# More constant products in the waits of TensorE, and another order of rounds for the recurrent tiles, in a two-block transformer kernel

## The chip, the cores and the metric

The kernel runs on one core of one Trainium2 chip. The metric is device time in microseconds from the first to the last instruction of the program with what lies around it, as the median of several executions. The five engines are TensorE (PE, with its weight loads shown apart as PEld), VectorE (DVE), ScalarE (ACT), GpSimd (POOL) and SyncE (SP, which issues most transfers).

## What is computed

Two layer stacks run one after the other on a sequence of 512 rows of 1024 numbers, in float32. Each stack has two layers. The first stack is attention of four kinds and a gated feed-forward block. Each layer of the second stack is a feed-forward block, a mixer, and a second feed-forward block. The change lies in that mixer, which joins three things:

```
p = rms_norm(x, mix_norm[l]) @ w_in[l]
pa, pb, pc = split_cols(p, GROUP_SPLITS)
ya = dsa_attention(pa, ...)            # picks 256 keys per query, then softmax attention, 8 heads
yb, v_first = rwkv7_time_mix(pb, ...)  # recurrence, 4 heads of 64
yc = gated_deltanet(pc, ...)           # recurrence, 4 heads of 64
x = x + jnp.concatenate([ya, yb, yc], axis=-1) @ w_out[l]
```

Both recurrences carry a 64 x 64 state for each head along the sequence. The kernel does both in chunks of 64 rows: inside a chunk a triangular system is solved, and only the state passes from chunk to chunk. At the end of `rwkv7_time_mix` and `gated_deltanet` each head's output is normalized, scaled and gated.

## The kernel before

The rows are cut in four tiles of 128. For the mixer each engine has its own program, written by the same Python generators, so that all engines step through the work in the same rounds. Within an engine the instructions run in the order in which the rounds wrote them; semaphores join the engines.

First come 32 attention units, named `("dsa", head, tile)`: tile 0 for eight heads, then tiles 3, 2 and 1. A unit forms scores on PE, takes the exponential on ACT, transposes it on PE (line 1077) and multiplies it by the values (L1088). Beside the units run the selection of keys on DVE and the last projections. `WAITS` (L745) says how many constant products `keep_warm` (L750) puts on PE ahead of a unit's transposes: 128 x 384 matmuls of constants into the bank that is about to be overwritten (L755).

After the units only the recurrent tiles are left. A tile (`rec_tile`, one version for each engine) goes through four parts:

- **prepared** (ends with `MADE`): lift, scale and decay. On PE transposes and products (L1484 to L1586), on ACT exponentials of the summed decays (L3248 to L3257), on DVE the scaled keys and queries. `KBn` (DVE L2536), `Qh` (L2543 and L2544, which wait for the exponential of L3250), `gcs` (L2546, a copy out of PSUM that waits for the last exponential, L3257), a reduction (L2548) and `KBx` (L2550 and L2552) follow each other there. On POOL `BT` (L3511, L3512) and, once `KBx` is there, `K2` and `K3` (L3514, L3515).
- **solved** (ends with `SOLVED`): five levels k. PE forms y (L1600), ACT copies it (L3306), PE forms d and dt (L1600 again), and DVE copies the wanted parts into the solution, D(k) (L2615) and Dt(k) (L2621). The next level's y waits for D(k).
- **passed** (ends with `PASSED`): the state goes through the tile's two chunks (PE L1666 to L1695, DVE L2640 and L2643), and the tile's output is formed (PE L1709 to L1725).
- **old**: the output's **additions** on DVE (L2658, twice), its **sums** (L2659 to L2664), the power -1/2 of the sums on POOL (L3556), then the scaling that waits for it (L2667) and gain, bonus and gate (L2669 to L2675).

`tile_rounds` sets the order. In a round of the later stage the tile that is being solved (j) makes a step, then the tile that is being prepared (j+1), then the old one (j-1), and then the one being prepared a second step. A solved tile's step on DVE is empty in every other round. With j = 1 and 2 there are three tiles at work, with j = 3 there is none left to prepare.

Of the kernel before, what the change touches and what calls it, by code (L numbers as in the profile page):

```python
# [201 lines left out]
class Book:  # L202
# [12 lines left out]
    def at(self, *key):  # L215

        if self.writing:
            return self.value[key]
        return self.value.get(key, ("", 0, "", 0))
# [193 lines left out]
def until(g, mark):  # L413
    return next(g, "end") is mark


def tile_rounds(tiles, clear):


    while not until(tiles[0], MADE):  # L420
        yield
    for j in range(4):
        solved, passed, made = False, j == 0, j == 3
        while not (solved and passed and made):
            if not solved:
                solved = until(tiles[j], SOLVED)
            if clear:
                made = made or until(tiles[j + 1], MADE)
            if not passed:
                passed = until(tiles[j - 1], PASSED)  # L430
                yield
                continue
            if j:
                next(tiles[j - 1], None)
            if clear:
                made = made or until(tiles[j + 1], MADE)
            yield
    while not until(tiles[3], PASSED):
        yield
    for _ in tiles[3]:  # L440
        yield


def build_program(nc, A, out, dbg):
    ctx = ExitStack()
    with ctx:
# [195 lines left out]
        def v4(ap):  # L642
            return ap.rearrange("p (h n) -> p h n", h=4)
# [78 lines left out]
        def tensor_program(pe):  # L722
# [7 lines left out]
            def bank(key, till, hold=False, of=None):  # L730
# [5 lines left out]
                if hold:  # L736
# [6 lines left out]


            WAITS = {("ln1", 0): (0, 10, 12), ("ln1", 1): (0, 10, 12), ("ln2", 0): (0, 0, 10),  # L745
                     ("rms", 0, 0): (20, 24, 0), ("dsa", 0, 3): 6, ("dsa", 5, 3): 9, ("dsa", 0, 2): 8,
                     ("dsa", 3, 2): 9, ("dsa", 1, 2): 4,
                     ("dsa", 5, 2): 8, ("dsa", 6, 2): 5}
            mm = partial(pe.matmul, skip_group_check=True)
            tr = partial(pe.transpose, identity=ident)  # L750
# [685 lines left out]
            def rec_tile(l, j, stock):  # L1436
                def get():
                    return stock.get()[0]
# [3 lines left out]
                def K(*k):  # L1442
                    return ("rec",) + k + (l, j)
# [160 lines left out]
                for k in range(1, 6):  # L1604
                    Yk = get()
                    for g in range(2):
                        b, free = bank(K("y", k, g), K("Y", k, g))
                        pe.wait_ge(*free)
                        pe.wait_ge(*at(*K("D", k - 1, g)))
                        each(b, g, N, Dm).then_inc(*S("y", k, g))  # L1610
                    if j == 3 and k == 4:
                        for q in ("dve", "act"):
                            pe.wait_ge(*at("dsa over", l, q))
                        to_T(("out", l), mx, lambda i, c: ("rec", "mixed", l, i), (0,))
                    yield
                    b, free = bank(K("d", k), K("D", k, 1), of=K("y", k, 0))
                    pe.wait_ge(*free)
                    pe.wait_ge(*at(*K("Dt", k - 1)))
                    for g in range(2):
                        pe.wait_ge(*at(*K("Y", k, g)))  # L1620
                        ins = each(b, g, Dt, Yk, 256 * g)
                    ins.then_inc(*S("d", k))
                    if k < 5:
                        b, free = bank(K("dt", k), K("Dt", k), of=K("y", k, 1))
                        pe.wait_ge(*free)
                        for g in range(2):
                            ins = each(b, g, Yk, Dt, 256 * g)
                        ins.then_inc(*S("dt", k))
                    if j == 3 and k == 4:
                        to_T(("out", l), mx, lambda i, c: ("rec", "mixed", l, i), (1,))  # L1630
                    stock.put(pe, l, Yk)
                    yield
# [95 lines left out]
                stock.put(pe, l, *RW, PN, Dm, X, WT, K2, F1, F3)  # L1728
                yield PASSED
                tmp = get()  # L1730
                yield
                yield
                stock.put(pe, l, Y, tmp, tmp2, VV, K3)
# [45 lines left out]
        def vector_program(v):  # L1779
# [10 lines left out]
            def step(ins, *key):  # L1790

                ins.then_inc(*v.sig(*(key or ("step",))))
                v.wait_ge(*v.own())
# [680 lines left out]
            def rec_tile(l, j, stock):  # L2474
# [180 lines left out]
                for par in range(2):  # L2655
                    yp = Y.rearrange("p (q r n) -> p q r n", q=4, r=2)[:, :, par, :]
                    v.wait_ge(*at(*K("o", par)))
                    step(tt(yp, yp, v4(psum_of(*K("o", par))[:, 0:256]), ALU.add), *K("Yo", par))  # L2658
                step(red(s1[:, 0:4], h64(yr, 4), op=ALU.add))  # L2659
                step(stt(h64(yr, 4), bc(s1[:, 0:4].unsqueeze(2), [P, 4, 64]), -1.0 / 64, h64(yr, 4), ALU.mult, ALU.add))  # L2660
                step(tt(tmp, Y, Y, ALU.mult))
# [77 lines left out]
        def scalar_program(s):  # L2739
# [467 lines left out]
            def rec_tile(l, j, stock):  # L3207
# [128 lines left out]
                tmp = get()  # L3336
                yield
                yield
                stock.put(s, l, Y, tmp, tmp2, VV, K3)

            def row_vectors(l):
# [85 lines left out]
        def pool_program(g):  # L3427
# [42 lines left out]
            def rec_tile(l, j, stock):  # L3470
                def K(*k):
                    return ("rec",) + k + (l, j)

                def S(*k):
                    return g.sig("rec", *k, l, j)

                def get():
                    buf, keys = stock.get()
                    for k in keys:
                        g.wait_ge(*at(*k))  # L3480
                    return buf

                RK, VV, QK, LW, UA, K3 = (get() for _ in range(6))
                yield
                KB, BK, tmp = get(), get(), get()
                yield
                yield
                yield
                nn = sml(j)
                g.wait_ge(*at(*K("nn")))  # L3490
                tt(nn[:, 0:12], nn[:, 0:12], half[:, 0:12], ALU.pow).then_inc(*S("nroot"))
                yield
                E1, E3X, E4 = get(), get(), get()
                stock.put(g, l, LW)
                r_, k_ = RK[:, 0:256], RK[:, 256:512]
                g.wait_ge(*at("pb2", l))
                g.wait_ge(*at(*K("v")))
                tt(tmp[:, 0:256], r_, k_, ALU.mult).then_inc(*S("rk0"))
                g.wait_ge(*g.own())
                tt(tmp[:, 0:256], tmp[:, 0:256], rows["r_k"], ALU.mult).then_inc(*S("rk"))  # L3500
                yield
                Qh, K2, BT = get(), get(), get()
                stock.put(g, l, UA)
                yield
                yield
                stock.put(g, l, tmp)
                F4, F3 = get(), get()
                g.wait_ge(*at(*K("DC")))
                g.wait_ge(*at(*K("BKg")))
                g.wait_ge(*at(*K("KBn")))  # L3510
                tt(BT[:, 0:256], BK[:, 0:256], E3X[:, 0:256], ALU.mult)  # L3511
                tt(BT[:, 256:512], k_, E3X[:, 0:256], ALU.mult).then_inc(*S("BT"))  # L3512
                g.wait_ge(*at(*K("KBx")))
                tt(K2, BK, E4, ALU.mult)  # L3514
                tt(K3[:, 0:256], k_, E4[:, 0:256], ALU.mult).then_inc(*S("K3"))  # L3515
                yield
                yield
                yield
                stock.put(g, l, E1, E3X, E4, BK, RK)
                F1, F2 = get(), get()  # L3520
                yield
                stock.put(g, l, QK, BT, Qh)
                yield
                DTN = get()
                RW = [get(), get()]
                yield
                yield
                N = get()
                yield
                yield  # L3530
                stock.put(g, l, F2)
                PN, Dm, Dt = get(), get(), get()
                yield MADE
                stock.put(g, l, DTN, F4)
                yield
                for k in range(1, 6):
                    Yk = get()
                    yield
                    stock.put(g, l, Yk)
                    yield  # L3540
                stock.put(g, l, Dt, N)
                yield SOLVED
                X, WT, tmp2 = get(), get(), get()
                yield
                stock.put(g, l, KB)
                yield
                yield
                yield
                Y = get()
                stock.put(g, l, *RW, PN, Dm, X, WT, K2, F1, F3)  # L3550
                yield PASSED
                tmp = get()
                s2 = sml(20 + j)
                yield
                g.wait_ge(*at(*K("s2")))
                tt(s2[:, 0:8], s2[:, 0:8], half[:, 0:8], ALU.pow).then_inc(*S("sroot"))  # L3556
                yield
                stock.put(g, l, Y, tmp, tmp2, VV, K3)

# [229 lines left out]
```

## Time and profile before

| | us |
|---|---|
| median of 3 executions | 3717.22 (3716.35 to 3720.41) |
| the profiled execution, its own time | 3723.15 |
| its span, first to last instruction | 3721.4 |
| PE busy | 3607.0 (97%) |
| DVE busy | 1972.5 (53%) |
| POOL busy | 1622.9 (44%) |
| ACT busy | 1502.8 (40%) |
| mean granted clock of TensorE | 0.989 |

Busy shares are means over stages that differ. The tiles' stage of the first layer lies at about 1988 to 2142 us of the span, that of the second at about 3158 to 3320 us. A granted clock of 1 is 2.4 GHz, of 0.5 it is 1.2 GHz. In a timeline the number in brackets is the time for which the engine stood idle before the row, and what ended it.

### The profile page before, as it was taken

The page shows a single profiled execution, that of the slowest core. Times are in us where ns is not written, and L with a number is a line of the kernel's source. Part 1 is how long each engine was busy: PE and PEld are TensorE (multiplying, and loading weights), DVE is VectorE, ACT ScalarE, POOL GpSimd, SP SyncE. Part 2 cuts the span into 40 slices and gives each one's busy share as a digit, 9 for nine tenths or more (in the row PEclk, how much of TensorE's full clock was granted, in tenths as well). Part 3 has the DMA queues.
Part 4 walks back from the last instruction along what each step waited for, and adds up shares of the span by engine and source line. Part 5 has one row for each costly group of instructions (what it writes and reads, how often), then busy time and mean ns, then how long its engine had stood idle before and what let it go on. Part 6 is the DMA issues. An engine that isn't in the chain of part 4 may idle for free.

```text
span 3721.4 us, 55653 instructions
## 1 busy us (share of the span) xinstructions
PE 3607.0 (97%) x23048; PEld 2992.8 (80%) x23048; DVE 1972.5 (53%) x3453; ACT 1502.8 (40%) x2665; POOL 1622.9 (44%) x883
## 2 busy tenths in 40 slices
PE   9999999999899999999999899999999999889999
PEld 8878888888788888888767788888888866788887
DVE  2356554344645544553677745544652496765552
ACT  3444333434433343333555343334333455424332
POOL 3114566421266635664322145664665322225664
PEclk9999999999999999999999999999999999999999
DMA  4103332311243224322210034323332220012332
GB/s 129 40 29 99 111 102 68 91 49 35 69 138 100 68 95 134 100 68 89 70 44 2 3 125 120 102 68 110 102 102 85 78 63 18 3 42 86 102 102 96
DMA packets 393404, 291.93 MB, mean 78 GB/s; under 512 B 17056, under 2 KB 355904, under 8 KB 393152
## 3 DMA queue, kind: packets, MB, share of 16 engines
q1 hardware_dynamic: 387728, 284.49, 25.0%
q10 hardware_dynamic: 5136, 2.70, 0.4%
q8 instruction: 182, 2.98, 0.3%
q0 software_dynamic: 288, 1.18, 0.1%
q14 instruction: 70, 0.57, 0.0%
HBM read 286.24 MB, written 2.10 MB: 77 GB/s over the span
## 4 chain that ended last, share of the span: by engine, by line
PE 83%; DVE 10%; ACT 4%; issue 1%; POOL 1%; ACTq 0%; DMA 0%; DVEq 0%; SPq 0%; POOLq 0%
PE ps L811 13%; PE ps L812 13%; PE ps L813 13%; PE ps L1040 4%; PE ps L1041 4%; PE ps L1042 4%; PE ps L943 3%; PE ps L940 3%; PE ps L942 3%; PE ps L1068 2%; PE ps L1600 2%; PE ps L1088 2%; PE ps L1077 1%; PE ps L1150 1%; PE ps L838 1%
## 5 line engine op out<-in xcount | busy, mean ns | idle before, releaser
L3449 POOL TENSOR_TENSOR wl<-wraw,wh 128x1024 fp32r<-128x1024 f32 (+1 forms) x424 | 1025.9, 2425 | 1558.5 <-ACT wh L2768 1555.0
L811 PE MATMUL ps<-x_T,wh 128*128 128x512 f32 (+1 forms) x2224 | 850.3, 382 | 0.0
L812 PE MATMUL ps<-x_T,wh 128*128 128x512 f32 (+1 forms) x2224 | 849.0, 382 | 0.0
L813 PE MATMUL ps<-x_T,wl 128*128 128x512 f32 (+1 forms) x2224 | 848.9, 382 | 0.0
L2768 ACT ACTIVATE wh<-wraw 128x1024 fp32r<-128x1024 f32 (+1 forms) x424 | 446.0, 1053 | 764.3 <-PE ps L813 490.9
L811 PEld LDWEIGHTS ps<-x_T,wh 128*128 128x128 f32 x2224 | 418.6, 188 | 81.2 <-issue 0.5
L813 PEld LDWEIGHTS ps<-x_T,wl 128*128 128x128 f32 x2224 | 418.5, 188 | 80.8
L812 PEld LDWEIGHTS ps<-x_T,wh 128*128 128x128 f32 x2224 | 418.5, 188 | 80.3 <-issue 0.5
L2046 DVE TENSOR_TENSOR scr<-scr,ps 128x512 f32<-128x512 f32 x132 | 90.6, 687 | 467.1 <-ACT scr L2923 467.1
L1040 PE MATMUL ps<-wh,h_T 128*128 128x512 f32 x672 | 262.4, 390 | 0.7 <-issue 0.4
L1041 PE MATMUL ps<-wl,h_T 128*128 128x512 f32 x672 | 261.5, 389 | 0.0
L1042 PE MATMUL ps<-wh,h_T 128*128 128x512 f32 x672 | 261.5, 389 | 0.0
L3445 POOL TENSOR_TENSOR wl<-arena,wh 128x512 fp32r<-128x512 f32 x126 | 187.2, 1489 | 122.4 <-ACT wh L2765 122.3
L2092 DVE SCALAR_TENSOR_TENSOR x_tm<-ps,x_tm 128x512 f32<-128x512 f32 x224 | 154.9, 692 | 157.6 <-PE ps L943 78.3
L3445 POOL TENSOR_TENSOR wl<-mix,wh 128x512 fp32r<-128x512 f32 x150 | 212.1, 1427 | 8.2 <-ACT wh L2765 8.2
L2053 DVE TENSOR_TENSOR scr<-scr,ps 128x512 f32<-128x512 f32 x96 | 65.9, 686 | 217.1 <-PE ps L813 216.5
L1040 PEld LDWEIGHTS ps<-wh,h_T 128*128 128x128 f32 x672 | 126.1, 188 | 30.7 <-POOL wl L3445 2.6
L1042 PEld LDWEIGHTS ps<-wh,h_T 128*128 128x128 f32 x672 | 126.1, 188 | 26.3
L1041 PEld LDWEIGHTS ps<-wl,h_T 128*128 128x128 f32 x672 | 126.1, 188 | 25.7
L2765 ACT ACTIVATE wh<-mix 128x512 fp32r<-128x512 f32 x150 | 91.8, 624 | 125.3 <-PE ps L813 47.8
L940 PE MATMUL ps<-wh,h_T 128*128 128x512 f32 x352 | 138.0, 392 | 0.0
L943 PE MATMUL ps<-wh,h_T 128*128 128x512 f32 x352 | 137.2, 390 | 0.0
(782 smaller groups left out, 6872.4 us busy)
## 6 DMA issues: line engine op xcount, KB each, us to landing
wraw<-in_ffn_w_gate_dram SPq DMA_DIRECT2D x88, 512.0 KB, 3.9
wraw<-in_ffn_w_up_dram SPq DMA_DIRECT2D x88, 512.0 KB, 3.9
wraw<-in_w_in_dram SPq DMA_DIRECT2D x82, 512.0 KB, 3.8
wraw<-in_w_gate_dram SPq DMA_DIRECT2D x44, 512.0 KB, 3.9
wraw<-in_w_up_dram SPq DMA_DIRECT2D x44, 512.0 KB, 3.9
mix<-in_ffn_w_down_dram SPq DMA_DIRECT2D x20, 1024.0 KB, 6.8
arena<-in_ffn_w_down_dram SPq DMA_DIRECT2D x12, 1024.0 KB, 6.3
wraw<-in_ffn_w_down_dram SPq DMA_DIRECT2D x24, 512.0 KB, 3.7
```

The costliest lines, as they stand in the source:

```text
L811: mm(b[:, t0:t1], wh[:, k, :], xTh[:, k, t0:t1], k == 0, False)
L812: mm(b[:, t0:t1], wh[:, k, :], xTl[:, k, t0:t1], False, False)
L813: ins = mm(b[:, t0:t1], wl[:, k, :], xTh[:, k, t0:t1], False, k == 7)
L940: mm(o, lh(k, j), wh[:, q, :], k == 0, False)
L943: ins = mm(o, ll(k, j), wh[:, q, :], False, k == K - 1 and not apart)
L1040: mm(b[:, :], hF[:, q, 0, m, t], wh[:, u, :], first and q == 0, False)
L1041: mm(b[:, :], hF[:, q, 0, m, t], wl[:, u, :], False, False)
L1042: ins = mm(b[:, :], hF[:, q, 1, m, t], wh[:, u, :], False, q == pairs - 1)
L2092: return stt(xs, b[:, :], -0.5 if minus else 0.5, xs, ALU.mult, ALU.add)
L2768: copy(hl_of(w)[0], raw_of(w)).then_inc(*s.sig("w", "hi", w))
L3445: tt(wl[:, u, :], fast_src(prod, q), wh[:, u, :].bitcast(F32), ALU.subtract).then_inc(*g.sig("w", "lo", w, u))
L3449: tt(wl, raw_of(w), wh.bitcast(F32), ALU.subtract).then_inc(*g.sig("w", "lo", w))
```

## The change

It has three parts.

1. **Constant products.** `WAITS` gets 5 products for the unit (4, 0) and 4 for (6, 0), and 13 instead of 9 for (5, 3) and 21 instead of 9 for (3, 2). In the solving of the last tile (j = 3), before the first level's y, 12 products stand (`keep_warm` in the loop of levels). Each of these places is passed once in each of the two layers.
2. **Order of a round.** The second step of the tile being prepared goes ahead of the old tile's step.
3. **Old tiles' sums.** One more `yield` on each engine: the sums come one round later than the additions. POOL's power and the last steps move with them.

```diff
@@ tile_rounds
+            if clear:
+                made = made or until(tiles[j + 1], MADE)
             if j:
                 next(tiles[j - 1], None)
-            if clear:
-                made = made or until(tiles[j + 1], MADE)
             yield
@@ WAITS
-                     ("rms", 0, 0): (20, 24, 0), ("dsa", 0, 3): 6, ("dsa", 5, 3): 9, ("dsa", 0, 2): 8,
-                     ("dsa", 3, 2): 9, ("dsa", 1, 2): 4,
+                     ("rms", 0, 0): (20, 24, 0), ("dsa", 4, 0): 5, ("dsa", 6, 0): 4, ("dsa", 0, 3): 6, ("dsa", 5, 3): 13, ("dsa", 0, 2): 8,
+                     ("dsa", 3, 2): 21, ("dsa", 1, 2): 4,
                      ("dsa", 5, 2): 8, ("dsa", 6, 2): 5}
@@ rec_tile of TensorE, levels of the solve
                         pe.wait_ge(*free)
+                        keep_warm(b, 12 if j == 3 and k == 1 and not g else 0)
                         pe.wait_ge(*at(*K("D", k - 1, g)))
@@ rec_tile of VectorE, after PASSED
                     step(tt(yp, yp, v4(psum_of(*K("o", par))[:, 0:256]), ALU.add), *K("Yo", par))
+                yield
                 step(red(s1[:, 0:4], h64(yr, 4), op=ALU.add))
@@ rec_tile of TensorE and of ScalarE, after PASSED
                 yield
                 yield
+                yield
                 stock.put(pe, l, Y, tmp, tmp2, VV, K3)
@@ rec_tile of GpSimd, after PASSED
                 tt(s2[:, 0:8], s2[:, 0:8], half[:, 0:8], ALU.pow).then_inc(*S("sroot"))
                 yield
+                yield
                 stock.put(g, l, Y, tmp, tmp2, VV, K3)
```

On PE and ACT nothing but the products moves. On DVE and POOL the order changes while j is 1, 2 and 3, in the same way in both layers. In the changed file the lines stand lower: DVE's by 2 up to the additions and by 3 from the sums on, POOL's by 4.

DVE, first layer, j = 1, before: the old tile's additions and sums (L2658 to L2664), then `Qh`, `gcs` and the reduction of the tile being prepared (L2543 to L2548), then D(k) (L2615).

```order
L2658 TENSOR_TENSOR wraw<-wraw,ps 128x4x64 x2
L2659 TENSOR_REDUCE small<-wraw 128x4
L2660 SCALAR_TENSOR_TENSOR wraw<-small,wraw 128x256
L2661 TENSOR_TENSOR wraw<-wraw 128x512
L2662 TENSOR_REDUCE small<-wraw 128x8
L2663 TENSOR_SCALAR small<-small 128x4
L2664 TENSOR_SCALAR small<-small 128x4
L2543 TENSOR_TENSOR wraw<-arena,spare 128x256
L2544 TENSOR_TENSOR wraw<-scr,spare 128x256
L2546 COPY small<-ps 128x4
L2548 TENSOR_REDUCE small<-scr 128x4
L2615 COPY_PREDICATED scr<-cr,ps 128x512
```

After D(k) and Dt(k) come `KBx` (L2550, L2552), then the old tile's L2667 to L2675, and only then D(k+1).

The same place after the change; L2545 to L2550 (before: L2543 to L2548) stand right ahead of these rows.

```order
L2660 TENSOR_TENSOR wraw<-wraw,ps 128x4x64 x2
L2617 COPY_PREDICATED scr<-cr,ps 128x512
L2623 COPY_PREDICATED arena<-cr,ps 128x512
L2552 TENSOR_TENSOR arena<-arena 128x256
L2554 TENSOR_TENSOR arena<-arena,spare 128x256
L2662 TENSOR_REDUCE small<-wraw 128x4
L2663 SCALAR_TENSOR_TENSOR wraw<-small,wraw 128x256
L2664 TENSOR_TENSOR spare<-wraw 128x512
L2665 TENSOR_REDUCE small<-spare 128x8
L2666 TENSOR_SCALAR small<-small 128x4
L2667 TENSOR_SCALAR small<-small 128x4
L2670 TENSOR_TENSOR wraw<-wraw,small 128x512
```

The sums now follow D(k) and `KBx`, and the scaling that needs POOL's power of them (now L2670) stands directly behind them. D(k+1) comes next, and the rest of the old tile's steps behind it.

DVE, first layer, j = 3 (nothing is prepared any more), before: sums, D(k), scaling, rest, D(k+1).

```order
L2664 TENSOR_SCALAR small<-small 128x4
L2615 COPY_PREDICATED spare<-cr,ps 128x512
L2621 COPY_PREDICATED arena<-cr,ps 128x512
L2667 TENSOR_TENSOR arena<-arena,small 128x512
L2669 TENSOR_TENSOR arena<-arena,pbuf 128x256
L2670 TENSOR_TENSOR arena<-arena 128x256
L2672 TENSOR_TENSOR mix<-arena,scr 128x256
L2673 TENSOR_TENSOR arena<-arena,pbuf 128x256
L2675 TENSOR_TENSOR mix<-arena 128x256
L2615 COPY_PREDICATED spare<-cr,ps 128x512
```

And after: D(k) has gone ahead of the sums; the rows here begin with the last of the sums.

```order
L2667 TENSOR_SCALAR small<-small 128x4
L2670 TENSOR_TENSOR spare<-spare,small 128x512
L2617 COPY_PREDICATED spare<-cr,ps 128x512
L2623 COPY_PREDICATED wraw<-cr,ps 128x512
L2672 TENSOR_TENSOR spare<-spare,pbuf 128x256
L2673 TENSOR_TENSOR spare<-spare,scr 128x256
L2675 TENSOR_TENSOR mix<-spare,scr 128x256
L2676 TENSOR_TENSOR spare<-spare,pbuf 128x256
L2678 TENSOR_TENSOR mix<-spare,arena 128x256
L1819 TENSOR_TENSOR h_T<-ps,h_T 128x512 x2
```

Sums, scaling and D(k+1) follow each other without anything between, and the rest of the old tile's steps now stands between D(k+1) and the last level's D(5), which comes behind L1819.

## Rows read from the trace of the kernel before

**Rows 1.** The page: busy time, share of the span and instructions of each engine.

```profile
PE 3607.0 (97%) x23048; PEld 2992.8 (80%) x23048; DVE 1972.5 (53%) x3453; ACT 1502.8 (40%) x2665; POOL 1622.9 (44%) x883
```

**Rows 2.** Chain of waits, first layer, j = 1: start us, us, what.

```profile
2055.43 0.74 DVE scr L2615
```

**Rows 3.** Timeline of DVE, j = 1: start us, us, engine, line, op, tiles, shapes, [idle before].

```profile
2043.29 0.42 DVE L2536 TENSOR_TENSOR arena<-scr,arena 128x256 f32<-128x256 f32 x1
...
2048.62 0.72 DVE L2615 COPY_PREDICATED scr<-cr,ps 128x512 f32<-128x512 int32 x1
...
2050.18 0.96 DVE L2552 TENSOR_TENSOR arena<-arena,spare 128x256 f32<-128x256 f32 x1
...
2051.90 1.37 DVE L2669 TENSOR_TENSOR wraw<-wraw,pbuf 128x256 f32<-128x256 f32 x1
2053.31 0.83 DVE L2670 TENSOR_TENSOR wraw<-wraw,arena 128x256 f32<-128x256 f32 x1
...
2055.43 0.73 DVE L2615 COPY_PREDICATED scr<-cr,ps 128x512 f32<-128x512 int32 x1
...
2058.28 0.69 DVE L2577 TENSOR_TENSOR spare<-ps,cr 128x512 f32<-128x512 f32 x1 [0.55 <-PE ps L1561]
2059.71 0.75 DVE L2615 COPY_PREDICATED scr<-cr,ps 128x512 f32<-128x512 int32 x1 [0.73 <-PE ps L1600]
```

**Rows 4.** Timeline of PE, the two waits of that stretch.

```profile
2048.19 0.33 PE L1515 MATMUL ps<-cr,scr 128*128 128x128 f32 x1 [1.48 <-DVE small L2546]
...
2049.49 1.97 PE L1600 MATMUL ps<-scr,spare 64*64 64x64 f32 x32 [0.64 <-DVE scr L2615]
```

**Rows 5.** Timeline of ACT, the exponentials that `Qh` and `gcs` wait for.

```profile
2044.88 0.41 ACT L3250 ACTIVATE arena<-ps 128x256 f32<-128x256 f32 x1
...
2045.98 0.26 ACT L3257 ACTIVATE small<-ps 128x4 f32<-128x4 f32 x1
```

**Rows 6.** Timeline of POOL in the stretch of rows 3.

```profile
2051.22 1.77 POOL L3514 TENSOR_TENSOR spare<-spare,wraw 128x512 f32<-128x512 f32 x1 [0.36 <-DVE arena L2552]
2052.95 0.91 POOL L3515 TENSOR_TENSOR scr<-arena,wraw 128x256 f32<-128x256 f32 x1
```

**Rows 7.** Timeline of DVE, j = 3.

```profile
2116.12 0.88 DVE L2658 TENSOR_TENSOR arena<-arena,ps 128x256 f32<-128x256 f32 x2 [1.52 <-ACT arena L3333]
...
2119.47 0.16 DVE L2664 TENSOR_SCALAR small<-small 128x4 f32<-128x4 f32 x1
...
2121.47 0.69 DVE L2667 TENSOR_TENSOR arena<-arena,small 128x512 f32<-128x512 f32 x1 [0.47 <-POOL small L3556]
2122.19 0.42 DVE L2669 TENSOR_TENSOR arena<-arena,pbuf 128x256 f32<-128x256 f32 x1
...
2128.01 0.72 DVE L2615 COPY_PREDICATED spare<-cr,ps 128x512 f32<-128x512 int32 x1 [1.13 <-PE ps L1600]
```

**Rows 8.** Timeline of POOL, j = 3: the power of the sums.

```profile
2119.80 1.64 POOL L3556 TENSOR_TENSOR small<-small 128x8 f32<-128x8 f32 x1 [27.40 <-DVE small L2664]
```

**Rows 9.** Timeline of PE, j = 3: d, then the next level's y.

```profile
2116.93 1.15 PE L1600 MATMUL ps<-spare,arena 64*64 64x64 f32 x32
...
2120.45 1.15 PE L1600 MATMUL ps<-spare 64*64 64x64 f32 x32 [1.43 <-DVE spare L2615]
```

**Rows 10.** Timeline of PE, the first level's y of the last tile.

```profile
2103.08 1.19 PE L1600 MATMUL ps<-spare 64*64 64x64 f32 x32 [2.60 <-DVE spare L2601]
```

**Rows 11.** Windows after it: busy PE, PEld, DVE, ACT, POOL, granted clock, DMA.

```profile
2103.00:2109.00 6.00, 5.82 (x140) 5.71 (x142) 3.18 (x8) 1.14 (x3) 0.00 (x0) 0.72 0.02 5
3281.00:3287.00 6.00, 5.87 (x148) 5.76 (x145) 2.84 (x7) 0.90 (x3) 0.00 (x0) 0.72 0.01 3
```

**Rows 12.** Timeline of PE: constant products, and transposes of units (4, 0), (3, 2).

```profile
2013.80 1.21 PE L755 MATMUL ps<-cr 128*128 128x384 f32 x6
...
1870.42 0.33 PE L1077 MATMUL ps<-cr,scr 128*128 128x128 f32 x1 [0.83 <-ACT scr L3171]
1957.70 0.44 PE L1077 MATMUL ps<-cr,scr 128*128 128x128 f32 x2 [2.17 <-ACT scr L3171]
```

More of the change, by code:

```diff
@@ L3556, in rec_tile @@
                 tt(s2[:, 0:8], s2[:, 0:8], half[:, 0:8], ALU.pow).then_inc(*S("sroot"))
+                yield
                 yield
```

## The prediction

> **What bounds the kernel now.** The page comes first [rows 1]: PE is busy for 97% of the span, DVE for 53%. That mean hides the one place that the change reorders, so the timeline of the recurrent tiles is read next, engine by engine, from one tile's `KBn` to the last level of the tile being solved. In the first layer with j = 1, DVE goes from the end of L2536 at 2043.71 to the start of the third L2615, D(5), at 2059.71: 16.00 us, in which it stood idle only twice, 0.55 and 0.73 us, both times for PE [rows 3]. So DVE bounds this stretch. The chain of waits agrees: it runs through D(k+1) on DVE, 0.74 us of L2615 [rows 2]. PE waits there 1.48 and 0.64 us [rows 4], but as the one who follows. With j = 3 it is mixed: DVE goes from 2117.00 (end of the additions, L2658) to D(5) at 2128.01, 11.01 us, with 0.47 us idle for POOL and 1.13 us for PE [rows 7]. Each of these stretches occurs twice for each layer (j = 1, 2) or once (j = 3), so there are four of the first kind and two of the second; the second layer has the same row pattern.
>
> **The order of rounds, j = 1.** The sum is a budget of DVE's time between the two ends named above. The work itself is the same; what changes is where DVE stands still.
>
> 1. Idle time for PE, 0.55 + 0.73 = 1.28 us, can go, since D(k) comes earlier and with it all of PE's part: -1.28.
> 2. `Qh` now comes directly behind `KBn`, at 2043.71. It waits for L3250 on ACT, which ends at 2045.29, and `gcs` for L3257, which ends at 2046.24 [rows 5]. ACT's order is not touched. Before, the old tile's additions and sums lay in that time. From the ACT-to-DVE hand-over of some 0.1 us: 1.67 us for `Qh`, and about 0.2 us more at `gcs`, since the two operations of `Qh` fill most of the second wait. Together +1.86.
> 3. Behind the last sum, L2664, now comes L2667, which waits for POOL's power of that sum. With j = 3 this can be read already: L2664 ends at 2119.63, the power runs for 1.64 us from 2119.80, and L2667 starts at 2121.47, 1.84 us after the sum [rows 7, 8]; two copies then lay between, and DVE was idle for only 0.47 of it. After the change nothing lies between, and D(k+1) is queued behind the wait: +1.84. POOL itself is free by then, because L3514 and L3515 follow `KBx`, ahead of the sums' end.
> 4. In this stretch DVE is slowed beside POOL. L2552, L2669 and L2670 took 0.96, 1.37 and 0.83 us [rows 3] where the same form takes 0.42 [L2669 in rows 7], 1.9 us too much, and each ended shortly after an operation of POOL did [rows 6]. After the change L2669 to L2675 run when POOL has only the power to do, so these 1.9 us go. In their place L2660 and L2661 lie beside L3514 and L3515. Whether these are slowed no row shows: at best 0, at worst the same 1.9. I take 1.0: L3514 starts right behind `KBx`, one short reduction ahead of L2660, and holds for about 1.1 us of its own; the two DVE operations then alternate with L3515. Net -0.9, between -1.9 and 0.
>
> Sum: -1.28 + 1.86 + 1.84 - 0.9 = +1.5 us, between +0.5 and +2.4. The four places give +6.0, between +2.0 and +9.6.
>
> The SBUF — State Buffer page of the Trainium skill (section "SBUF: two separate sides") says that DVE and GpSimd share a port pair under an exclusive lock, which a DVE operation with two SBUF operands takes and for which the later one waits in full. L2660 and L2661 are of that kind. By that rule the low end of item 4 is out of reach; the three stretched rows agree with it. Without it the total below would come out 4 us lower.
>
> A delay of D(5) passes on whole: with j = 1 and 2 DVE then has work without a break up to L2601, for which PE waits 2.60 us [rows 10].
>
> **The order with j = 3.** D(k) now follows the additions. d starts at 2116.93 and takes 1.15 us [rows 9], so D(k) waits until about 2118.2, 1.2 us, and Dt(k) 0.3 us more for the product behind it. PE then need not wait 1.43 us for y [rows 9]. But the sums follow, then the 1.84 us for POOL, in front of D(k+1), and the rest of the old tile's steps moves between D(k+1) and D(5). Budget: 11.01 - 0.47 - 1.13 + 1.2 + 0.3 + 1.84 = 12.75 us, +1.75. So the 1.43 us that PE gains are given back two levels later. Twice: +3.5.
>
> **The clock.** With j = 1 D(k) comes near 2048.6 instead of 2049.3, and PE does y, d, dt and the transposes in about 5 us, while D(k+1) ends only near 2056.8. PE then stands idle for about 3 us. A wait of 2.60 us [rows 10] was followed by 6 us at a mean granted clock of 0.72 [rows 11], that is (1 - 0.72) x 6 = 1.7 us of lost work. The clock changes between 2.4 and 1.2 GHz; L1600 with 32 records took 1.97 us at the lower level [rows 4] against 1.15 [rows 9]. Half of the 1.7 us falls into time in which DVE is late anyway. So 0 to 0.85 us for each place, 0.3 taken: +1.2 for four.
>
> **The products.** Six took 1.21 us [rows 12], at most 0.20 each. In the units they stand in waits for the exponential: 5 in 0.83 us, 12 in 2.17 us [rows 12], with two further places alike. They fill these waits nearly to the end. Cost: 0, at worst 1.0 us in all for the two layers. They win nothing there: none of these four waits is followed by a lower clock in this trace. The 12 in front of the last tile's first y, at most 2.4 us, fit in its wait of 2.60 us [rows 10]. There the clock fell in both layers, 1.7 us of work each [rows 11], and PE was the one waited for (DVE busy 3.18 of 6 us). If the products keep it up, that is worth at most 1.7 us, less where something else is late; 1.3 taken. Twice: -2.6, between -3.4 and 0.
>
> **Sum.** +6.0 + 3.5 + 1.2 - 2.6 = +8.1 us. The profiled execution (3723.15 us, span 3721.4) would become 3731.3. It lies 5.9 us above the median of the runs, 3717.22, so the measured median becomes 3725.3. With all low ends 2.0 + 3.5 + 0 - 3.4 = +2.1, 3719.3; with all high ends 9.6 + 3.5 + 3.4 + 1.0 = +17.5, 3734.7.
>
> **Rivals.**
> - *Faster: the waits of PE go and nothing replaces them.* This holds if `Qh` does not wait for ACT and POOL's power is hidden. Then DVE loses all its idle time, 4 x 1.28 + 2 x 1.6 = 8.3 us, and with the products' 2.6 us the time is 3706.3. For it: PE's 1.48, 0.64 and 1.43 us are real waits for DVE. Against it: ACT's ends at 2045.29 and 2046.24 and the 1.84 us of POOL, which the new order puts on DVE uncovered. It decides if either of the two is under 0.5 us.
> - *No change.* The order's cost is at its low end because DVE is not slowed beside POOL any more, and the products give all they can: 3717 to 3720. The waits then only change hands.
> - *Slower still: the clock.* The idle 3 us of PE bring the lower level in all four places and in the critical part, and the products don't hold it in the last tile: about 3734. It decides if the stretches after D(k+1) run at 0.72 or less.
> - *The products spill,* because the exponentials come before they end: 0.2 us for each place in excess, under 1 us in all; it changes no sign.
>
> **How the numbers follow.** A difference under 0.2% (7.4 us, so 3709.8 to 3724.6) can't be told from no change here. The forecast's mechanism gets 0.62; its central value lies just beyond that line, so 0.38 of it are slower and 0.24 within. Rival one 0.16, all faster; no change 0.11; the clock 0.11, slower. Faster 0.16, same 0.35, slower 0.49. The range leaves out most of rival one's lower half and the last of the clock's upper end: 3708 to 3734.
>
> **What would show it.** Right: in DVE's timeline with j = 1 an idle 1.6 us or so ahead of `Qh`, ended by ACT, and 1.8 us ahead of the scaling (now L2670), ended by POOL, in six places; PE's wait for `gcs` gone, but a wait of about 3 us for D(k+1) in its place; D(5) 1.5 us later after `KBn` than before; the windows behind the last tile's first y at a clock of 1. Wrong: no idle time of DVE in either place, or D(5) at the same distance or nearer to `KBn`.

## The result, and the profile after

The changed kernel takes 3728.87 us (median of 11 executions, 3724.93 to 3735.1), the kernel before 3717.99 in the same comparison (11 executions). The ratio is 1.0028, 95% interval 1.0021 to 1.0036: about 10.9 us slower. 3725.3 had been predicted, slower as the likeliest sign; the time lies inside the range. The profiled execution of after took 3735.1 us, its span is 3733.3 us, at a mean granted clock of 0.987; it is the longest of the eleven, 6.2 us above their median, and every row of after below is from it.

The page's busy time (as rows 1): PE has 74 instructions more, and DVE and POOL do the same work as before.

```profile
PE 3623.1 (97%) x23122; PEld 3009.5 (81%) x23122; DVE 1969.2 (53%) x3453; ACT 1502.7 (40%) x2665; POOL 1620.0 (43%) x883
```

DVE's timeline with j = 1 answers to [rows 3]: start us, us, engine, line, op, tiles, shapes, [idle before].

```profile
2041.81 0.42 DVE L2538 TENSOR_TENSOR arena<-scr,arena 128x256 f32<-128x256 f32 x1
2043.93 0.43 DVE L2545 TENSOR_TENSOR wraw<-arena,spare 128x256 f32<-128x256 f32 x1 [1.70 <-ACT arena L3253]
...
2046.35 0.72 DVE L2617 COPY_PREDICATED scr<-cr,ps 128x512 f32<-128x512 int32 x1
...
2048.81 1.15 DVE L2663 SCALAR_TENSOR_TENSOR wraw<-small,wraw 128x256 f32<-128x256 f32 x1
2049.99 1.10 DVE L2664 TENSOR_TENSOR spare<-wraw 128x512 f32<-128x512 f32 x1
...
2053.91 0.69 DVE L2670 TENSOR_TENSOR wraw<-wraw,small 128x512 f32<-128x512 f32 x1 [1.82 <-POOL small L3560]
2054.63 0.72 DVE L2617 COPY_PREDICATED scr<-cr,ps 128x512 f32<-128x512 int32 x1
...
2061.73 0.75 DVE L2617 COPY_PREDICATED scr<-cr,ps 128x512 f32<-128x512 int32 x1 [1.90 <-PE ps L1600]
```

Both waits that the prediction put on DVE are there: 1.70 us for ACT ahead of `Qh`, 1.82 us for POOL ahead of the scaling. D(5), the last row, starts 19.50 us after the end of `KBn` (L2538) instead of 16.00; 1.90 us of that DVE stood idle for PE.

PE in the same stretch (as rows 4): the wait for `gcs` is gone, the wait for D(k+1) is 3.11 us, and the y behind it takes 1.86 us, at the lower clock (29 records take 1.08 us at the upper one).

```profile
2047.22 1.15 PE L1600 MATMUL ps<-scr,spare 64*64 64x64 f32 x32 [1.56 <-DVE scr L2617]
2055.41 1.86 PE L1600 MATMUL ps<-scr,spare 64*64 64x64 f32 x29 [3.11 <-DVE scr L2617]
```

POOL (as rows 6): `K2`, beside which L2663 and L2664 are slow, and the power, for which DVE waits.

```profile
2048.40 1.28 POOL L3518 TENSOR_TENSOR wraw<-spare,wraw 128x512 f32<-128x512 f32 x1 [1.68 <-DVE arena L2554]
...
2052.17 1.64 POOL L3560 TENSOR_TENSOR small<-small 128x8 f32<-128x8 f32 x1 [1.62 <-DVE small L2667]
```

DVE with j = 3 (as rows 7): the additions, D(k), the end of the sums, the scaling and D(5).

```profile
2119.03 0.87 DVE L2660 TENSOR_TENSOR spare<-spare,ps 128x256 f32<-128x256 f32 x2 [1.58 <-ACT spare L3336]
2121.04 0.73 DVE L2617 COPY_PREDICATED spare<-cr,ps 128x512 f32<-128x512 int32 x1 [1.14 <-PE ps L1600]
...
2127.38 0.69 DVE L2670 TENSOR_TENSOR spare<-spare,small 128x512 f32<-128x512 f32 x1 [2.26 <-POOL small L3560]
...
2132.69 0.71 DVE L2617 COPY_PREDICATED spare<-cr,ps 128x512 f32<-128x512 int32 x1
```

From the additions' end (2119.90) to D(5) it is 12.79 us, before 11.01; in the second layer 12.43.

Windows of after (as rows 11): us, busy PE, PEld, DVE, ACT, POOL, granted clock, DMA. Behind the last tile's first y the clock is now 1.00 in both layers, but further on in the same tile of the first layer it is 0.54 for 11 us.

```profile
2107.20:2113.20 6.00, 5.77 (x189) 5.66 (x190) 4.34 (x10) 1.15 (x3) 0.00 (x0) 1.00 0.01 3
2129.00:2140.00 11.00, 9.56 (x161) 8.82 (x162) 6.95 (x15) 2.90 (x7) 0.00 (x0) 0.54 0.01 3
3288.50:3294.50 6.00, 5.58 (x176) 5.30 (x177) 4.34 (x11) 1.15 (x3) 0.00 (x0) 1.00 0.01 3
```

Windows by tile, j = 1, 2, 3 in the first layer, each from its D(0) to the next. After:

```profile
2023.86:2065.91 42.05, 35.65 (x834) 32.07 (x832) 30.90 (x69) 19.32 (x47) 8.93 (x8) 0.92 0.01 3
2065.91:2106.64 40.73, 34.68 (x831) 31.54 (x832) 30.79 (x69) 15.42 (x40) 8.93 (x8) 0.96 0.01 3
2106.64:2149.64 43.00, 37.02 (x907) 34.54 (x906) 24.54 (x52) 10.73 (x25) 1.64 (x1) 0.81 0.01 3
```

The kernel before with the products alone (e1_products, below), as the measure of an undelayed tile:

```profile
2025.26:2063.78 38.52, 33.06 (x834) 29.27 (x832) 31.57 (x70) 19.48 (x47) 9.79 (x8) 1.00 0.01 3
2063.78:2102.31 38.53, 34.85 (x831) 31.25 (x832) 31.58 (x69) 15.55 (x40) 9.80 (x8) 0.96 0.01 3
2102.31:2140.10 37.79, 32.64 (x908) 30.54 (x906) 24.38 (x51) 10.57 (x25) 1.64 (x1) 0.95 0.01 3
```

So each tile lost 2.2 to 5.2 us, and in each the granted clock is no higher than in the other kernel. These are two single executions: over both layers the tiles' windows differ by 20.6 us, the medians of the two kernels, each against its own kernel before, only by 12.2. The trace of after lies 6.2 us above its median and that of e1_products 2.0 below, so the windows show more than the median execution lost. How much is order and how much is clock was the question for the experiments.

### The profile page after: what moved, and what is told of

Same layout as the page of the kernel before. It is cut to its first block, busy times and chain, and to the rows that moved or that the text cites. A ratio compares the mean times of both kernels' runs of the same rounds, so it can differ in the third digit from the quotient of the medians.

```text
span 3733.3 us, 55793 instructions
## 1 busy us (share of the span) xinstructions
PE 3623.1 (97%) x23122; PEld 3009.5 (81%) x23122; DVE 1969.2 (53%) x3453; ACT 1502.7 (40%) x2665; POOL 1620.0 (43%) x883
## 4 chain that ended last, share of the span: by engine, by line
PE 83%; DVE 10%; ACT 4%; issue 1%; POOL 1%; DMA 0%; ACTq 0%; DVEq 0%; SPq 0%; POOLq 0%
PE ps L811 13%; PE ps L812 13%; PE ps L813 13%; PE ps L1040 4%; PE ps L1041 4%; PE ps L1042 4%; PE ps L943 3%; PE ps L940 3%; PE ps L942 3%; PE ps L1068 2%; PE ps L1600 2%; PE ps L1088 2%; PE ps L1077 1%; PE ps L1150 1%; PE ps L838 1%
```

## Experiments

Each edit is against the kernel before, unless it says otherwise. "Products" are the change's first part as a whole, "swap" its second, "later sums" its third.

**The three parts apart.** e1_products (cut to the entries that change):

```diff
+("dsa", 4, 0): 5, ("dsa", 6, 0): 4, ("dsa", 5, 3): 13, ("dsa", 3, 2): 21
+keep_warm(b, 12 if j == 3 and k == 1 and not g else 0)
```

> All the constant products of the change, in the order of rounds of the kernel before. Theory A (the loss comes from the order alone: DVE stands still for ACT ahead of Qh and for POOL ahead of the scaling): 2.6 us faster than before, between 3.4 faster and no change, with the granted clock at 1 behind the last tile's first y. Rival B (the products spill over their waits and delay what follows): 2 to 6 us slower than before, with the transposes of the units ending later.

Measured 3717.25 us, ratio 0.9995 (0.9987 to 1.0004). The last tile took 37.79 instead of 39.03 us in the first layer and 37.97 instead of 39.78 in the second, so the products did there what was expected; D(5) did not move. In the whole time nothing can be told.

e2_moves: swap and later sums, no products.

> Both moves of the change (order of a round, sums a round later) without any of its products. Theory A: 13 to 14 us slower than before, that is the change's 10.9 us and the products' 2.6 us on top, with 1.8 us of idle DVE ahead of the scaling in six places and 1.7 us ahead of Qh in four. Rival B (products spill): under 8 us slower, since the products' share of the loss is gone.

Measured 3736.03 us, 1.0045 (1.0033 to 1.0057), 17 us slower than before and some 3 us above what was expected. The waits of DVE are those of after.

e3_swap:

```diff
+            if clear:
+                made = made or until(tiles[j + 1], MADE)
             if j:
                 next(tiles[j - 1], None)
-            if clear:
-                made = made or until(tiles[j + 1], MADE)
```

> Only the order of a round: the tile being prepared makes its second step ahead of the old tile; additions and sums stay together, D(k) and KBx lie between the sums and the scaling. Theory A: the wait for ACT ahead of Qh stays (1.7 us in four places), the wait for POOL is covered again, and with j = 3 nothing changes: D(5) 0.6 to 1.9 us later after KBn than before in four places, 2.4 to 7.6 us slower in all. Rival (POOL's power is the whole loss): no change.

Measured 3730.03 us, 1.0034 (1.0022 to 1.0046): missed. DVE's scaling (L2667) waits 3.73 us for POOL, in all four places:

```profile
2055.12 0.69 DVE L2667 TENSOR_TENSOR wraw<-wraw,small 128x512 f32<-128x512 f32 x1 [3.73 <-POOL small L3556]
```

and POOL's timeline says why:

```profile
2051.47 1.27 POOL L3514 TENSOR_TENSOR wraw<-spare,wraw 128x512 f32<-128x512 f32 x1 [4.32 <-DVE arena L2552]
2052.70 0.73 POOL L3515 TENSOR_TENSOR scr<-arena,wraw 128x256 f32<-128x256 f32 x1
2053.38 1.64 POOL L3556 TENSOR_TENSOR small<-small 128x8 f32<-128x8 f32 x1
```

The swap exchanges the two tiles' steps on every engine. On POOL the power now stands behind `K2` and `K3`, which wait for `KBx`, though DVE had finished the sums (L2664) at 2049.39, 4 us before the power began.

e4_later_sums (one `yield` ahead of the sums, one on every engine):

> Only the added yields: the sums a round behind the additions, in the order of rounds of the kernel before. Theory A: the wait for POOL ahead of the scaling stays (1.8 us in six places), the wait for ACT ahead of Qh is about 0.8 us, since the additions fill half of it. POOL now has its power ahead of BT in its queue, so the transposes of BT on PE come late too. With j = 3 as in the change, +1.75 us for each layer; with j = 1 and 2 D(5) 0.5 to 2 us later in four places: 5 to 12 us slower in all. Rival (the wait for ACT is the whole loss): no change or 2 us slower.

Measured 3730.48 us, 1.003 (1.0018 to 1.0042), as expected. So without the products each move alone costs some 12 us and both together some 17 (e2_moves): their costs don't add. With both, the sums follow `KBx`, and the scaling waits 1.82 us for POOL instead of 3.73.

e11_swap_power: the swap, with POOL's power a round earlier, so that its queue is the old one.

```diff
+            if clear:
+                made = made or until(tiles[j + 1], MADE)
             if j:
                 next(tiles[j - 1], None)
-            if clear:
-                made = made or until(tiles[j + 1], MADE)
@@ GpSimd
-                yield
                 g.wait_ge(*at(*K("s2")))
                 tt(s2[:, 0:8], s2[:, 0:8], half[:, 0:8], ALU.pow).then_inc(*S("sroot"))
+                yield
```

> The swap of a round's order alone, as e3_swap, but POOL takes the power a round earlier, so that its queue has the kernel before's order: the power ahead of L3511 to L3515 and not behind them. DVE's order is that of e3_swap. Theory (e3_swap's loss of 12 us was POOL's queue: the power waited behind K2 and K3, which wait for KBx, 3.73 us on DVE in four places): the idle time ahead of the scaling falls from 3.73 us to under 0.5, DVE's wait for ACT ahead of Qh stays at 1.6 us, D(5) comes 16 to 17.8 us behind KBn instead of 19.5, and the time is 3717 to 3724. Rival (the swap itself costs, by ACT's wait and the contention beside POOL): the time stays at 3728 or more.

Measured 3726.7 us, 1.0031 (1.0018 to 1.0043): missed too, in an instructive way. The 3.73 us are gone, but D(5) came only 1.1 to 1.5 us sooner (18.6 and 18.0 us behind `KBn`). DVE's rows show what came in their place:

```profile
2051.15 1.10 DVE L2667 TENSOR_TENSOR wraw<-wraw,small 128x512 f32<-128x512 f32 x1
2052.29 0.84 DVE L2669 TENSOR_TENSOR wraw<-wraw,pbuf 128x256 f32<-128x256 f32 x1
2053.17 1.38 DVE L2670 TENSOR_TENSOR wraw<-wraw,arena 128x256 f32<-128x256 f32 x1
2054.58 0.83 DVE L2672 TENSOR_TENSOR mix<-wraw,spare 128x256 f32<-128x256 f32 x1
```

Against 0.69, 0.42, 0.43 and 0.42 us of these lines in e3_swap that is 2.19 us: these operations now run beside POOL's, where in e3_swap they ran after them. ACT's wait of 1.70 us ahead of `Qh` stayed. POOL's queue explains the 3.73 us, but not the loss of e3_swap; most of that is the swap itself. Against the kernel before, where DVE beside POOL already lost 1.9 us in this stretch, the meeting with POOL adds only 0.3; the larger part of the 2.0 to 2.6 us by which D(5) comes later is ACT's uncovered wait (1.70 and 1.55 us).

**Is it POOL's wait?** e7_power_covered: the changed kernel with one more round between sums and scaling.

```diff
@@ VectorE, beyond the change
+                yield
                 v.wait_ge(*at(*K("sroot")))
@@ GpSimd, behind the power; TensorE and ScalarE at the end
+                yield
```

> The changed kernel with one more round between the sums and the scaling, so that D(k+1) lies between them and the power runs beside it. Theory: the 1.8 us of idle DVE ahead of the scaling go in all six places, the 1.7 us ahead of Qh stay. D(5) with j = 1 and 2 at the distance from KBn that it had before (16.0 us), with j = 3 0.4 us later: 2 us faster than before to 1 us slower. Rival (the wait for ACT is the larger part): still 5 us or more slower than before.

Measured 3717.92 us, 0.9998 (0.999 to 1.0007), as expected. The scaling waits

```profile
2052.84 0.69 DVE L2672 TENSOR_TENSOR wraw<-wraw,small 128x512 f32<-128x512 f32 x1 [0.37 <-POOL small L3563]
```

instead of 1.82 us, since D(k+1) now stands ahead of it; D(5) comes 15.8 to 16.1 us behind `KBn`, without idle time for PE in front of it:

```profile
2057.33 0.73 DVE L2618 COPY_PREDICATED scr<-cr,ps 128x512 f32<-128x512 int32 x1
```

ACT's 1.7 us remain, but what they cost is paid for by DVE's idle time for PE (1.28 us before), which is gone, and by less lost beside POOL (1.14 us for 1.9). One round's distance between request and use takes back the whole loss. It also takes PE's waits of 3.1 us away (the longest are now 1.7 us with j = 1 and 2), so this run does not part the order from the clock.

**Is it the clock?** e6_warm_level5: the changed kernel with 15 products ahead of the fifth level's y (3.1 us wait), for j = 1 and 2.

> The changed kernel with 15 more constant products on PE ahead of the last level's y, for j = 1 and 2, where PE now waits 3.1 us for D(k+1). DVE's order and its two new waits are the same. Theory: the clock stays at 2.4 GHz there, DVE's idle time ahead of D(5) (1.90, 0.71, 1.81 and 0.81 us in the changed kernel's trace) goes, and the time is 3 to 5 us below the changed kernel's, 6 to 8 us above before. Rival (the clock follows what DVE does and costs nothing by itself): no difference from the changed kernel.

Measured 3728.49 us, 1.0025 (1.0017 to 1.0034): no gain in the median, missed. Its windows for j = 1 and 2:

```profile
2022.85:2062.77 39.92, 35.73 (x849) 31.85 (x847) 30.72 (x69) 18.20 (x45) 8.93 (x8) 1.00 0.01 3
2062.77:2105.73 42.96, 39.21 (x846) 35.29 (x847) 30.67 (x70) 16.30 (x43) 8.93 (x8) 0.92 0.01 3
```

Where the wait was filled the tile gained 2.1 us; the next one, whose y is filled as well, lost 2.2 to a lower clock that now came behind a wait of 1.1 us at its start. The last tiles took 39.61 and 41.31 us instead of 43.00 and 42.52; so the tiles of this trace are 4.5 us shorter than those of after in all, though the medians differ by 0.4 only. So in e12_warm_all every wait of PE above 1 us, that the trace of e6 showed from j = 1 to D(5) of the last tile, got products:

```diff
-keep_warm(b, 12 if j == 3 and k == 1 and not g else 0)
+keep_warm(b, {(3, 1): 12, (2, 1): 5, (1, 4): 7, (2, 4): 7, (1, 5): 15, (2, 5): 15, (3, 5): 7}.get((j, k), 0) if not g else 0)
@@ product x
+                keep_warm(b, 10 if j == 3 else 0)
```

> The changed kernel with constant products in every wait of TensorE over 1 us that its trace shows from the second tile on: as e6_warm_level5 (15 ahead of the fifth level's y for j = 1 and 2), and 5 ahead of the first level's y for j = 2 (wait 1.13 us), 7 ahead of the fourth level's for j = 1 and 2 (1.56 us), 7 ahead of the fifth level's for j = 3 (1.85 and 1.50 us), 10 ahead of product x of the last tile (L1645, 2.27 us). At most 0.2 us for each product, so none reaches beyond its wait. Theory (the lower clock is the price of these waits, and e6 gained nothing because it left others that are long enough): the granted clock is 1.00 in the tiles j = 1 to 3, the tiles j = 2 take 40 us instead of e6's 43.0 and 43.4, the last ones 39 us instead of 39.6 and 41.3, and the time is 3719 to 3723. Rival (a lower clock that is kept away here comes at another place of the kernel or of the same tiles): the time stays at 3726 to 3730, as in e6, and the clock in these tiles is again under 0.95 somewhere.

Measured 3723.0 us, 1.0009 (0.9999 to 1.0018): some 6 us below the changed kernel, as the theory had it. Windows, j = 1, 2, 3:

```profile
2025.01:2064.96 39.95, 37.48 (x859) 33.54 (x858) 30.71 (x69) 18.23 (x45) 8.94 (x8) 1.00 0.01 3
2064.96:2104.82 39.86, 37.98 (x857) 33.93 (x856) 30.72 (x69) 16.33 (x43) 8.93 (x8) 1.00 0.01 3
2104.82:2144.93 40.11, 36.34 (x924) 33.81 (x923) 24.56 (x52) 10.63 (x25) 1.64 (x1) 0.93 0.01 3
```

DVE's waits for ACT and POOL are still in this kernel (1.71, 1.82, 2.26 us), and D(5) comes without idle time for PE:

```profile
2055.08 0.69 DVE L2671 TENSOR_TENSOR wraw<-wraw,small 128x512 f32<-128x512 f32 x1 [1.82 <-POOL small L3561]
...
2060.80 0.71 DVE L2618 COPY_PREDICATED scr<-cr,ps 128x512 f32<-128x512 int32 x1
```

Only the clock is held. What is left against e1_products, 1.43, 1.33 and 2.32 us for a tile (the last partly clock, at 0.93), is the order.

**A better order.** If uncovered waits are the loss, the old tile's work should be cut where POOL's power has something to hide behind, and the additions should stay in front of `Qh` to cover ACT. e8_rest_later (before, products, and gain, bonus and gate a round later):

> The kernel before with the products, and with one round more between the scaling and the rest of the old tile's steps, so that D(k+1) goes ahead of the rest. Neither of the two new waits arises. Theory: DVE's idle 1.28 us ahead of D(5) is filled; D(5) 0.8 us earlier after KBn in four places, the products' gain on top: 3 to 8 us faster than before. Rival (PE, not DVE, sets that stretch): no more than the products alone give.

Measured 3717.26 us, 0.9997 (0.9988 to 1.0006): missed in the whole time, though D(5) came 14.7 us behind `KBn`, 1.3 us sooner. In its trace the last tiles give part of that back: D(5) came 11.67 and 12.14 us behind the additions instead of 11.01, and they took 38.9 us instead of 37.8 and 38.0 in e1_products. All tiles together are 3.1 us shorter than there, in an execution 4.7 us below its own median.

e9_split_sums (before, products, and):

```diff
@@ VectorE
                 step(stt(h64(yr, 4), bc(s1[:, 0:4].unsqueeze(2), [P, 4, 64]), -1.0 / 64, h64(yr, 4), ALU.mult, ALU.add))
+                yield
                 step(tt(tmp, Y, Y, ALU.mult))
...
+                yield
                 v.wait_ge(*at(*K("sroot")))
@@ GpSimd: one ahead of the power and one behind it; TensorE and ScalarE: two at the end
+                yield
```

> The kernel before with the products and another cut of the old tile's steps: additions and the first two sums stay ahead of Qh, where they fill the wait for ACT; squares and second sums go behind KBx; the scaling goes behind D(k+1), where the power is covered; POOL's power a round later. Theory: no idle time of DVE ahead of Qh over 0.2 us and none ahead of the scaling, D(5) 2.3 us earlier after KBn in four places, with j = 3 0 to 0.4 us later, the products' gain on top: 9 to 12 us faster than before. Rival (the stretch is set by PE's own work): no more than 4 us faster.

Measured 3715.95 us, 0.9987 (0.9978 to 0.9996), some 5 us by the ratio: half of what was expected. D(5) came 13.85 us behind `KBn`, but the last tiles took 41.1 us. There the rest of the old tile's work stood ahead of D(5) (at 2125.20), and PE waited for it.

```profile
2125.98 0.48 PE L1645 MATMUL ps<-arena,scr 64*64 64x64 f32 x4 [2.39 <-DVE spare L2618]
```

D(5) itself was not late: it came 24.23 us behind D(0), in e1_products 24.21. All of the loss lies behind it (16.86 us to the tile's end instead of 13.58), where PE, after that wait, ran at the lower clock. The window from 2125 to 2141 us:

```profile
2125.00:2141.00 16.00, 12.89 (x228) 12.04 (x230) 6.89 (x15) 2.88 (x7) 0.00 (x0) 0.62 0.01 2
```

e10_split_two makes the same cut only where the old tile is 0 or 1 (`if j < 2:` ahead of each new `yield`).

> The kernel before with all constant products, and with the old tile's work cut as in e9_split_sums (a round's end between the mean-free first half and the squares, POOL's power a round later, the scaling behind D(k+1)), but only for the old tiles 0 and 1, which are old while j = 1 and 2. The old tiles 2 and 3 are worked off as in the kernel before. Theory (what counts is whether POOL's power and ACT's exponentials are covered by other work of DVE; e9 lost in its last tile what it had won, because there the rest of the old tile's steps stood ahead of D(5)): D(5) at 13.85 us behind KBn in all four places, as in e9 (before: 16.0); D(5) with j = 3 at 11.0 us behind the additions, as before; last tiles 37.8 us as in e1 instead of 41.1. 4 x 2.1 us against e1 (3717.25): about 3709. Rival (what is won at DVE is lost again to TensorE's lower clock somewhere in the same stage): the anchors move as above, but more low-clock stretches come in these stages and the time is 3714 to 3717.

Measured 3709.52 us, 0.9977 (0.9968 to 0.9987): faster than both kernels, by what the sum of 4 x 2.1 us had said. That the sum is met is partly luck: in the trace three of the four tiles are 2.1 to 2.2 us shorter than in e1_products, but the fourth (j = 2, first layer) took 39.43 us at a clock of 0.91, 0.9 us more, and the last ones 38.4 and 38.3 us instead of 37.8 and 38.0. DVE does not wait ahead of `Qh`, and the scaling waits 0.60 us:

```profile
2047.86 0.69 DVE L2668 TENSOR_TENSOR wraw<-wraw 128x512 f32<-128x512 f32 x1
...
2051.99 0.69 DVE L2676 TENSOR_TENSOR wraw<-wraw,small 128x512 f32<-128x512 f32 x1 [0.60 <-POOL small L3571]
```

e10w (5 products more ahead of product x, j = 1 and 2):

> As e10_split_two, and with 5 constant products more ahead of TensorE's L1645 (product x of the tile being solved), where it waits 1.2 us for D(5) while j = 1 and 2; 5 products take at most 1.0 us. Theory of the clock as a separate cost: the lower clock that fell after this wait in e9 (6.8 us from 2064 us on) does not come, and the time is up to 3 us below e10_split_two, 3706 to 3709. Rival (the lower clock comes at another wait of the same stage instead, as in e6_warm_level5): no difference from e10_split_two, or up to 1 us more where the products spill.

Measured 3709.74 us, 0.9974 (0.9966 to 0.9983): no difference. In its trace the tile j = 2 of the first layer did take 36.38 us at a clock of 1.00 instead of 39.43, but the whole span is 0.5 us longer than that of e10_split_two (3708.4 for 3707.9). What the tile won was lost between the tiles' stages of the two layers, a stretch that took 2.5 us longer; why, the runs do not show.

## Why the prediction was right, and where its parts were not

- **What bounds the stretch.** Right: DVE, between `KBn` and D(5). That a delay of D(5) passes on whole is right too: in the first layer of after it came 3.53 and 2.19 us later than in e1_products, and these tiles took 3.53 and 2.20 us longer.
- **ACT's wait, POOL's wait, contention, j = 1 and 2.** Right, term by term: 1.70 us and 0.1 more for 1.86 (the idle time in the four places is 1.70, 1.70, 1.55 and 1.35); 1.82 for 1.84; and L2663 and L2664 took 1.15 and 1.10 us for 0.42 and 0.69, an excess of 1.14 for the 1.0 taken (POOL's `K2` took 1.28 us for the 1.1 assumed). Without the idle time for PE at its end, D(5) came 17.6, 17.5, 17.5 and 17.1 us behind `KBn`, 1.1 to 1.6 us later than the 16.0 of before for the 1.5 predicted (before has 16.0 in three of the four places and 17.33 in the fourth, e1_products 16.0 in all four); e12_warm_all, where that idle time is 0, has 17.1 to 17.4.
- **The order with j = 3.** Right: 1.78 and 1.42 us for 1.75. POOL's wait was 2.26 and 1.91 us for 1.84.
- **The idle time for PE.** "1.28 us can go" failed. It came back as 0.7 to 1.9 us in front of D(5), because the work of PE behind its 3.1 us of waiting fell to the lower clock: y, d and dt with j = 1, only what follows y with j = 2 (29 records of y took 1.08 us there). With that wait filled, in e6_warm_level5 and e12_warm_all, the idle time is 0.
- **The clock.** This is the term that was mis-sized: +1.2 us in all. "Half of the 1.7 us falls into time in which DVE is late anyway" and "0.3 taken" don't hold: in front of D(5) PE was the late one. And with j = 3 no clock was charged at all, though the same order makes PE wait 1.85 us for y and 1.44 and 2.26 us for D(5); there the clock was 0.54 for 11 us. By the medians the changed kernel is 5.9 us slower than e12_warm_all. That is not the price of the change's own waits alone: the products of e12_warm_all also hold the clock where the kernel before lets it fall (0.96 with j = 1 and 0.91 with j = 3 in the first layer of its trace), and the kernel before with all its waits filled was not run.
- **The products.** Right in place and size (1.24 and 1.81 us of the last tile in e1_products for 1.3 each). What they give in the whole time stayed under what could be measured there.
- **The sum.** Predicted were 9.5 for the order less 2.6 for the products, 6.9, and 1.2 for the clock: +8.1 us. Measured were 5.0 us with the clock held (e12_warm_all, 3723.0 against 3717.99) and 5.9 more without: +10.9. So the total was near by luck: one term was too high and the other too low. The order's terms hold in the tiles (the windows of e12_warm_all and e1_products differ by 8.8 us over the six tiles, 9.5 predicted), while the medians of the two, each against its own kernel before, differ by 5.0 + 1.4 = 6.4 only. The two profiled executions lie 1.6 us above and 2.0 below their medians, which is enough for that difference; the interval of e12_warm_all alone reaches from -0.4 to +6.7 us. It stays open why e2_moves, without products, lies some 7 us above the changed kernel when the products alone gave 1.4: the trace of after, its longest execution, is only 0.6 us shorter than that of e2_moves.
- **The rivals.** "Faster" was ruled out by its own condition: neither ACT's nor POOL's wait was under 0.5 us. The rival of the clock met its own condition: the 6 us from the late y on ran at a clock of 0.50, 0.72, 0.50 and 0.72 in the four places (from 2055.40, 2097.45, 3236.50 and 3277.80 us in after). It was wrong on the last tile's first y, where the products held the clock. The measured time lies between the two, 3.6 us above the forecast and 5.1 below this rival.

That POOL's uncovered wait is the loss and a part of it comes by way of the clock is borne out by e7_power_covered, where the whole loss goes with that wait, and by e12_warm_all, where the wait stays and about half of the loss goes with the lower clock. That the swap's loss is POOL's queue fell with e11_swap_power.

## What to carry to other kernels

Ahead of a move in an in-order queue, list for each moved instruction the answer that it needs from another engine, and what will stand between request and answer: here one round between sums and scaling was worth 11 us. A move in a shared round moves every engine's queue, so read all of them. Price an engine's new wait not only by its length but by the clock at which the work behind it runs, and, where a wait is filled, look again for the lower clock: in e6_warm_level5 it came back one tile later.

## What the runs showed of the hardware

- **Of a DVE and a POOL operation that overlapped, the later one grew.** In after L2663 started 0.41 us behind POOL's L3518 and took 1.15 us instead of 0.42. In e10_split_two the squares (L2668, above) started just ahead of POOL's `K2`; they kept their 0.69 us, and POOL took 1.78 us instead of 1.28:

```profile
2047.90 1.78 POOL L3527 TENSOR_TENSOR spare<-spare,wraw 128x512 f32<-128x512 f32 x1 [0.78 <-DVE arena L2557]
```

  The SBUF — State Buffer page of the Trainium skill (section "SBUF: two separate sides") describes such a lock, held for a whole instruction by whichever starts first. Both rows agree to 0.15 us: a full wait for the other's end would make 1.29 us of L2663 and 1.93 of L3527, an estimate from these rows. Not every pair does it: in before L2544 started 0.21 us behind POOL's power and kept its 0.42 us.
- **An idle time can cost less than it lasts.** 3.73 us of waiting in e3_swap, taken away, gave 1.1 to 1.5 us in e11_swap_power, since the work that moved into it met POOL.
- **The lower clock moves.** In after it fell behind the waits of 3.1 us and, in the last tile of the first layer, behind one of 1.85; with the former filled (e6_warm_level5) it fell behind waits of 1.1 to 2.3 us, with no gain in the median; with all of them filled it was 1.00 for j = 1 and 2 in both layers.
